# Weight slabs laid out in DRAM by SBUF partition: one 16 KB run per partition in place of rows of 2 KB or 4 KB

**Trace summary.** How to read it: one execution, slowest core, us unless ns; L and a number is a source line. 1 busy time by engine, 2 the same in 40 slices (tenths; PEclk the granted TensorE clock), 3 DMA queues, 4 the chain that set the end, 5 groups by cost and what they waited for, 6 DMA issues and landing times.

```text
span 1166.4 us, 21822 instructions
## 1 busy us (share of the span) xinstructions
PE 1064.1 (91%) x8635; PEld 713.1 (61%) x8635; DVE 375.9 (32%) x885; ACT 244.3 (21%) x490; POOL 216.3 (19%) x306
## 2 busy tenths in 40 slices
PE   5999999999989989899999998946999999999992
PEld 4445764456745757677677754425776767777671
DVE  3100838967858656100000004344111111111110
ACT  4111232116755345200000002121101101011010
POOL 1000110201000000030000010011444444444442
PEclk9999999998989999999999999976999999999996
DMA  9642655336000256960200046076896997999964
GB/s 350 224 154 103 213 160 198 118 115 205 1 1 1 74 194 241 301 168 1 108 37 0 1 163 253 19 267 247 285 334 222 363 372 254 343 375 381 372 228 135
DMA packets 103858, 221.06 MB, mean 190 GB/s; under 512 B 9901, under 2 KB 18141, under 8 KB 103442
## 3 DMA queue, kind: packets, MB, share of 16 engines
q1 hardware_dynamic: 90048, 181.73, 43.3%
q0 software_dynamic: 13712, 38.19, 11.2%
q10 hardware_dynamic: 18, 0.04, 0.0%
HBM read 203.43 MB, written 19.13 MB: 191 GB/s over the span
## 4 chain that ended last, share of the span: by engine, by line
PE 80%; DVE 8%; ACT 4%; issue 3%; DMA 3%; POOL 0%; SPq 0%; DVEq 0%; ACTq 0%; POOLq 0%
PE ps L2153 18%; PE ps L2044 12%; PE ps L1697 10%; PE ps L2164 9%; PE ps L2055 6%; PE ps L2099 4%; PE ps L1725 3%; PE ps L1744 3%; PE ps L1658 2%; PE ps L1640 2%; DMA mem<-in_w_ada 2%; DMA mem<-in_x_sample 1%; PE ps L2158 1%; PE ps L1826 1%; ACT mem L988 1%
## 5 line engine op out<-in xcount | busy, mean ns | idle before, releaser
L2153 PEld LDWEIGHTS ps<-mem 128*64 128x64 f32 x3584 | 199.5, 138 | 25.0 <-issue 21.7
L2153 PE MATMUL ps<-mem 128*64 128x128 f32 x3584 | 210.5, 276 | 2.3 <-DVE mem L1602 0.9
L2044 PE MATMUL ps<-mem 128*128 128x320 f32 x512 | 139.2, 432 | 1.1 <-DVEq L1400 1.1
L2044 PEld LDWEIGHTS ps<-mem 128*128 128x128 f32 x512 | 97.2, 190 | 41.7 <-issue 1.3
L1697 PE MATMUL ps<-mem 128*128 128x512 f32 (+1 forms) x320 | 113.3, 514 | 1.8 <-ACT mem L948 0.9
L2164 PE MATMUL ps<-mem 128*64 128x512 f32 x448 | 107.1, 596 | 4.2 <-DVE mem L1616 1.2
L1697 PEld LDWEIGHTS ps<-mem 128*128 128x128 f32 x320 | 54.1, 190 | 58.6 <-issue 58.6
L761 POOL TENSOR_TENSOR mem<-mem 128x320 f32<-128x320 f32 x16 | 13.7, 858 | 389.8 <-DVEq L1441 389.8
L1640 PE MATMUL ps<-mem 128*128 128x128 f32 x432 | 64.9, 288 | 17.6 <-DVE mem L1469 7.5
L1438 DVE TENSOR_TENSOR mem<-mem,ps 128x320 f32<-128x320 f32 x32 | 15.6, 487 | 192.8 <-PE ps L2055 192.8
L1614 DVE TENSOR_TENSOR mem<-mem,ps 128x128 f32<-128x128 f32 x56 | 16.1, 288 | 189.3 <-PE ps L2153 189.3
(11 more groups left out here) (301 smaller groups left out, 1243.2 us busy)
## 6 DMA issues: line engine op xcount, KB each, us to landing
mem<-in_w_exp_gate SPq DMA_DIRECT2D x16, 2048.0 KB, 14.6
mem<-in_w_exp_up SPq DMA_DIRECT2D x16, 2048.0 KB, 17.7
mem<-in_w_exp_down SPq DMA_DIRECT2D x16, 2048.0 KB, 23.8
mem<-in_w_ada SPq DMA_DIRECT2D x12, 2048.0 KB, 14.6
mem<-in_w_in SPq DMA_DIRECT2D x9, 2048.0 KB, 14.0
mem<-in_cache_b_k SPq DMA_DIRECT2D x8, 1024.0 KB, 5.7
mem<-in_cache_b_v SPq DMA_DIRECT2D x8, 1024.0 KB, 8.8
mem<-in_w_out SPq DMA_DIRECT2D x2, 2048.0 KB, 12.0
```

The costliest lines, as they stand in the source:

```text
L2044: last = mm(b[:, 0:320], w[:, k, P * (m % 4):P * (m % 4) + P], hT[:, k, 320 * h:320 * h + 320], start=(k == 0), stop=(k == KD - 1))
L2153: last = mm(b[UNIT * h:UNIT * h + UNIT, 0:P], x_, w[:, k, 256 * h + P * c:256 * h + P * c + P], start=(k == 0), stop=(k == KD - 1), skip_g ...
```

**Starting point.**

- time, median of 3 runs: 1167.74 us (1165.42 to 1169.52)
- span of the profiled execution: 1166.4 us
- TensorE matmul busy: 1064.1 us (91%)
- VectorE, ScalarE, GpSimd busy: 375.9, 244.3, 216.3 us
- DMA: 221.06 MB in 103,858 packets, mean 190 GB/s
- of this SyncE's queue q1: 90,048 packets, 181.73 MB
- of this GpSimd's queue q0: 13,712 packets, 38.19 MB

**Reference program.**

```python
mod = silu(c) @ w_ada + b_ada                         # 1024 x 6144
h = rms_norm(x, norm1_g) * (1 + sc1) + sh1
qa, ka, va, qi, ki, wi, qb, kb, vb, gl = split(h @ w_in)    # 1024 x 4676
o_a = dsa_block(...)            # indexer, top-k keys, attention over them
o_b = stick_breaking_block(...)
merged = gates[0] * (o_a @ w_branch_a) + gates[1] * (o_b @ w_branch_b)
x = x + g1 * (merged @ w_out)
h = rms_norm(x, norm2_g) * (1 + sc2) + sh2
for e in range(16):             # grouped experts, the top 2 of each token
    hidden = silu(h @ w_gate[e]) * (h @ w_up[e])      # 1024 x 512 each
    y = y + gate[:, e] * (hidden @ w_down[e])         # 512 x 1024
x = x + g2 * y
```

**Change tried.** The host writes each weight slab into DRAM in the order in which it lies on chip: for each partition its 8 rows of 2 KB (k, n) or its 4 rows of 4 KB, one after the other. The loads then name that array as it is. Sizes, places on chip, order and waits of the loads stay, except that w_branch_a comes by one transfer of 2 MB instead of two of 1 MB. The part "kiwi" (68 columns) has 8 rows of 272 bytes per partition, which now lie together in DRAM. Cache, x, constants and the indirect transfers stay as they are.

```diff
-        def by_k(w, c, n, k=KD):
-            return w[:, c:c + n].rearrange("(k p) n -> p k n", k=k)
-
         def slab_moves(s, n):
 
             f, k8, k4 = slab[n % NSLAB], slab_k[n % NSLAB], slab_4[n % NSLAB]
             if s[0] == "ada":
-                return [(k8, by_k(w_ada, 512 * s[1], 512))]
+                return [(k8, a["w_ada"][s[1]])]
             if s[0] == "in":
                 w = 68 if s[1] == "kiwi" else 512
-                return [(k8[:, :, 0:w], by_k(w_in, COL[s[1]], w))]
+                return [(k8[:, :, 0:w], a[f"w_in_{COL[s[1]]}"])]
             if s[0] == "gl":
-                return [(k8, by_k(w_in, COL["gl"] + D * s[1] + 512 * s[2], 512))]
-            if s[0] == "bra":
-                w = a["w_branch_a"][0].rearrange("(g r d) n -> g d r n", g=AKV, r=REP)
-                return [(k4[HD * g:HD * g + HD], w[g]) for g in range(AKV)]
-            if s[0] == "brb":
-                return [(k4, by_k(a["w_branch_b"][0], 0, D, 4))]
+                return [(k8, a[f"w_in_{COL['gl'] + D * s[1] + 512 * s[2]}"])]
+            if s[0] in ("bra", "brb"):
+                return [(k4, a["w_branch_a" if s[0] == "bra" else "w_branch_b"])]
             if s[0] == "wo":
-                return [(k8, by_k(a["w_out"][0], 512 * s[1], 512))]
+                return [(k8, a["w_out"][s[1]])]
...
             def expert_part(e, w):
 
                 k = 3 * (e % 3) + w
-                src = a[("w_exp_gate", "w_exp_up", "w_exp_down")[w]][0, e].rearrange("(k p) n -> p k n", p=P)
+                src = a[("w_exp_gate", "w_exp_up", "w_exp_down")[w]][e]
                 sp.dma_start(mw[k].rearrange("p (k n) -> p k n", k=4 if w == 2 else KD), src).then_inc(w_ld[k], 16)
...
+def laid_out(inputs):
+
+    def by_partition(w, k, n):
+        s = w.shape
+        w = np.asarray(w).reshape(s[:-2] + (k, P, s[-1] // n, n))
+        return np.ascontiguousarray(np.moveaxis(w, (-4, -3, -2, -1), (-2, -3, -4, -1)))
...
+    out["w_ada"] = by_partition(np.asarray(inputs["w_ada"])[0], KD, 512)
...
+    out["w_exp_gate"] = by_partition(np.asarray(inputs["w_exp_gate"])[0], KD, DE)[:, 0]
+    out["w_exp_up"] = by_partition(np.asarray(inputs["w_exp_up"])[0], KD, DE)[:, 0]
+    out["w_exp_down"] = by_partition(np.asarray(inputs["w_exp_down"])[0], 4, D)[:, 0]
+    return out
```

More of the change, by code:

```diff
@@ L352, in build @@
         xs = a["x_sample"].rearrange("b s d -> (b s) d")
-        w_in, w_ada = a["w_in"][0], a["w_ada"][0]
         modd, h2d, yd = scratch
@@ L664, in _ @@
                     for g in range(2):
-                        sp.dma_start(gx[g], by_k(w_in, COL["gl"] + D * g + 512, 512)).then_inc(gx_ld[g], 16)
+                        sp.dma_start(gx[g], a[f"w_in_{COL['gl'] + D * g + 512}"]).then_inc(gx_ld[g], 16)
             def expert_part(e, w):
                 k = 3 * (e % 3) + w
-                src = a[("w_exp_gate", "w_exp_up", "w_exp_down")[w]][0, e].rearrange("(k p) n -> p k n", p=P)
+                src = a[("w_exp_gate", "w_exp_up", "w_exp_down")[w]][e]
                 sp.dma_start(mw[k].rearrange("p (k n) -> p k n", k=4 if w == 2 else KD), src).then_inc(w_ld[k], 16)
@@ L2199 @@
         "b_router", "w_exp_gate", "w_exp_up", "w_exp_down"]
+def laid_out(inputs):
[3 more added lines that the diff above has]
+        return np.ascontiguousarray(np.moveaxis(w, (-4, -3, -2, -1), (-2, -3, -4, -1)))
+    w_in = np.asarray(inputs["w_in"])[0]
+    names = {c: 68 if n == "kiwi" else 512 for n, c in COL.items() if n != "gl"}
+    names.update({COL["gl"] + 512 * i: 512 for i in range(4)})
+    out = {f"w_in_{c}": by_partition(w_in[:, c:c + n], KD, n)[0] for c, n in names.items()}
+    out["w_ada"] = by_partition(np.asarray(inputs["w_ada"])[0], KD, 512)
+    out["w_out"] = by_partition(np.asarray(inputs["w_out"])[0], KD, 512)
+    out["w_branch_a"] = np.ascontiguousarray(
+        np.asarray(inputs["w_branch_a"])[0].reshape(AKV, REP, HD, D).transpose(0, 2, 1, 3).reshape(P, REP, D))
+    out["w_branch_b"] = by_partition(np.asarray(inputs["w_branch_b"])[0], 4, D)[0]
+    out["w_exp_gate"] = by_partition(np.asarray(inputs["w_exp_gate"])[0], KD, DE)[:, 0]
+    out["w_exp_up"] = by_partition(np.asarray(inputs["w_exp_up"])[0], KD, DE)[:, 0]
+    out["w_exp_down"] = by_partition(np.asarray(inputs["w_exp_down"])[0], 4, D)[:, 0]
+    return out
 def _out_shapes():
@@ L2215 @@
     arrays, a = {}, {}
-    given = {n: np.ascontiguousarray(inputs[n]) for n in _INS}
+    given = {n: np.ascontiguousarray(inputs[n]) for n in _INS if not n.startswith("w_") or n == "w_router"}
     given.update(host_constants())
+    given.update(laid_out(inputs))
     for name, arr in given.items():
```

**Effect.** Change in run time: +4.6%.

| | time, median | ratio to before (95% interval) |
|---|---|---|
| before | 1167.26 us | |
| changed | 1219.68 us | 1.0464 (1.0439 to 1.0488) |

The changed kernel is slower by 52 us. (Between the two, code lines are shifted by 7: L2153 of before is L2146 after, L1640 is L1633, L819 is L812. In the runs further down the same lines stand 1 to 10 lines lower than in the changed kernel.)

A forecast was written before the change was run, and what follows sets the result against it. TensorE was taken to bound the kernel where the change acts, so earlier weights help only where a transfer ends a wait. Sum: 1167.7 - 1.5 + 12 + 2 = 1180 us, range 1162 to 1218 us.

The forecast's parts named there:

- The start: At TensorE's 3.8 us wait for the second w_ada slab: longer rows and a little clock give together -1 to -2 us.
- The reload of x beside the first experts' weights: Reload of x_prompt and x_sample beside four expert parts: if turns are by row, it ends after 28 us, 12 to 13 later.
- turns even in bytes: At the reload of x: queues share bytes about equally; if that stays, all waits shrink a little, time 1164 us.
- The expert stage: Gathers of 6.1 us and 6.7 us, sharing engines with weights, would stretch: +2 us, more in the upper range.
- some 10 us: In the expert stage: the room that the row gather was said to have when gathers stretch.
- The way to a faster kernel that the forecast allowed for: At the queues' turns: they stay even in bytes, all waits shrink a little, 1164 us; faster was given 0.22.

**Why the prediction had the direction right and the size wrong.**

The main cause: rows of 16 KB take the DMA engines away from GpSimd's transfers. Of the 52.9 us between the profiled executions 40.2 lie in the expert stage, where TensorE came to wait for GpSimd's gathers, and 14.3 at the reload of x; the rest is 1.6 us of gain. An engine gave the two queues turns, and while weights flowed about one row of weights passed for each row of GpSimd's, whatever its length (605 rows of 2 KB beside 592 rows of x, 574 of 8 KB beside 599, 400 of 16 KB beside 464); a row of 16 KB takes 611 ns, one of 2 KB 84 ns. With the new order in DRAM kept but each row cut to 2 KB again the kernel took 1166.7 us (ratio to before 1.0005), with rows of 8 KB 1184.57 us, with the 16 KB of the change 1219.68 us. So the length of a row does it, and not the place in DRAM; and limiting the weights in the queue to two parts of 2 MB, with rows of 16 KB, left the time at 1223.33 us, so the pile-up in the queue does not do it.

- The start: forecast -1 to -2 us. Weights came at 431 GB/s in place of 386, and the first projection began 3.0 us earlier (0.5 us earlier with rows of 2 KB in the new order, which moved at 386 GB/s like before). The wait for the second w_ada slab, which the forecast went by, fell from 3.8 to 1.2 us, but it fell to 1.6 us with those rows of 2 KB too, so the rate is not what shortened it. When the gate and branch projections ended, at about 687 us, 0.9 us of the gain was left; 1.7 us went where these projections began, with a granted clock of 0.91 (1.00 before) and 64 matmuls in 19.16 us instead of 17.46. Near the forecast.
- The reload of x beside the first experts' weights: forecast 28 us to landing and +12 us. It landed after 27.0 us (15.3 before), TensorE stood still for 12.5 us instead of 2.5, and the stretch from the output projection to the first expert grew by 14.3 us. Right in mechanism and nearly in size. The rest is clock: the next 16 matmuls of the output projection, behind the pause, took 9.18 us instead of 7.03 (granted clock 0.77, 1.00 before), and the first 48, ahead of it, 22.54 us instead of 20.84 (0.92, 1.00 before).
- The forecast read the state before wrongly, though: it took the 15.3 us of the reload for queues that shared the bytes about equally, which kept turns even in bytes alive as the other outcome. The turns were by row before the change too: while both queues moved, 592 rows of x of 4 KB passed with 605 rows of weights of 2 KB, so x had two thirds of the bytes. It looked like less than half because the first row of x moved only some 4 us after the issue, with weights alone until then.
- The expert stage: forecast +2 us, with "some 10 us" of room for the gather of a unit's rows. This is the step that failed, and it is the mis-sized term: the stage grew by 40.2 us, 29.6 of idle time and 10.6 of matmuls at a lower clock (0.95 instead of 0.99). The forecast looked at the one gather that TensorE waits for, by itself. But GpSimd has three transfers per unit in one queue (rows in, result added to DRAM, scale rows in), and issues in order: a late scale or a late add holds up the issue of the next gather. Before, this loop had 3.0 to 3.3 us of room in the 12.07 us of a unit, and TensorE set the pace. With 16 KB rows beside it a scale gather took 12 to 14 us, 3.6 where no weights flowed, and the loop took 17 to 19 us, 8.6 to 8.8 where no weights flowed. TensorE then waited 31.7 us for gathers.
- An estimate from the packet records gives the size: GpSimd's queue moved 7,040 rows in the 28 units, 251 for each, some 168 ns a row. With one row of weights to each over 16 engines these take 251 x (168 + 84 ns) / 16 = 4.0 us beside rows of 2 KB and 251 x (168 + 611 ns) / 16 = 12.2 us beside rows of 16 KB. The loop's 9 us of before, and 8 us more, make 17 us, against TensorE's 12.2 us for a unit.
- The two terms are separate: with 16 KB rows in all slabs but the parts of experts 3 to 15, which were read in rows of 2 KB and 4 KB as before, the kernel took 1176.35 us; its expert stage lasted 339.2 us (340.9 before, 381.2 changed), while the reload still landed after 26.9 us.
- The way to a faster kernel that the forecast allowed for, turns that stay even in bytes, did not occur: while x was reloaded 464 rows of 4 KB passed with 400 rows of 16 KB. The Trainium skill (DMA: Bandwidth & Descriptors, SWDGE vs HWDGE vs iDMA) says that an engine changes over only at packet boundaries, and gives at most 4096 B as the size preferred for a packet. The trace doesn't show packets of that size: beside rows of 2 KB, two of which would fill one, the turns were one row for one row (605 beside 592), as beside rows of 8 KB (574 beside 599) and of 16 KB.

**What to carry to other kernels.**

Lengthening the rows of a bulk transfer sped that transfer here (386 to 431 GB/s) and slowed the transfers of another queue on the same engines (a reload of x from 15.3 to 27.0 us); look for who shares them, above all for small gathers on the path. For such a chain don't compare one latency with one slack: walk the whole loop of the issuing engine, with all its transfers in one queue, and compare its period with that of the engine that sets the pace. Here it had a quarter of its period to spare, and a few us more on each transfer made it the one that sets the pace.

**What the runs showed of the hardware that was not expected.**

- The turns between the two queues were by single rows, at 2 KB as at 16 KB: 1.02 rows of 2 KB, 0.96 rows of 8 KB and 0.86 rows of 16 KB passed for each row of 4 KB of x. In the expert stage rows of 2 KB of GpSimd's queue passed so too: 126 beside 123 rows of 16 KB (931 to 937 us of the changed kernel).
- The rate of the weights goes with the length of the row: from 18 to 24 us 386 GB/s with rows of 2 KB in the old and in the new order, 418 with 8 KB, 431 with 16 KB.
- With two parts at a time in flight the expert stage was no shorter than with three (391.4 us and 381.2 us, one profiled execution each; the times, 1223.33 and 1219.68 us, overlap in their runs).
- Short pauses of TensorE cost twice here: in the changed kernel's expert stage 29.6 us more of idle time came with 10.6 us more of busy time for the same 4200 matmuls.
